# State-space products moved from POOL to DVE, the gated norm's root to ACT, the eighth chunk of x in a buffer of its own

**Profiler page.** How to read it: one execution, slowest core, us unless ns; L and a number is a source line. 1 busy time by engine, 2 the same in 40 slices (tenths; PEclk the granted TensorE clock), 3 DMA queues, 4 the chain that set the end, 5 groups by cost and what they waited for, 6 DMA issues and landing times.

```text
span 1691.2 us, 25498 instructions; the slowest of 8 cores (1687.4 to 1691.2 us)
## 1 busy us (share of the span) xinstructions
PE 1644.6 (97%) x9562; PEld 889.5 (53%) x9562; DVE 710.0 (42%) x1328; ACT 398.3 (24%) x763; POOL 189.2 (11%) x357
## 2 busy tenths in 40 slices
PE   4999999999899999999999999999999999999997
PEld 3887775444467667445444444444444444444443
DVE  4587667777765555547212111221112112111235
ACT  4543224667532222012110001110011100011013
POOL 1121113555400000000000000000000000000000
PEclk9999999999999999999999999999999999999999
DMA  9876424424184154662743545443544443544423
GB/s 229 204 160 126 90 47 73 76 51 74 26 176 73 33 96 79 172 100 39 126 79 57 81 70 100 75 75 51 100 75 75 75 75 63 96 78 79 84 68 157
DMA packets 23002, 154.78 MB, mean 92 GB/s; under 512 B 2560, under 2 KB 2816, under 8 KB 5568
## 3 DMA queue, kind: packets, MB, share of 16 engines
q0 software_dynamic: 17552, 124.66, 41.9%
q1 hardware_dynamic: 5328, 28.48, 4.9%
HBM read 260.54 MB, written 8.39 MB: 159 GB/s over the span
## 4 chain that ended last, share of the span: by engine, by line
PE 93%; DVE 2%; issue 2%; ACT 1%; DMA 1%; POOL 0%; DVEq 0%; ACTq 0%; POOLq 0%
PE psum L519 91%; PE psum L522 2%; DVE arena L549 1%; DMA arena<-w_v 1%; ACT arena L540 1%; DVE arena L558 1%; POOL arena L549 0%; DVE arena L553 0%; ACT L540 0%; DVEq L378 0%; DVEq L397 0%; POOL arena L553 0%; DVE arena L562 0%; ACTq L397 0%; POOLq L397 0%
## 5 line engine op out<-in xcount | busy, mean ns | idle before, releaser
L519 PE MATMUL psum<-arena 128*128 128x512 bf16 (+3 forms) x8826 | 1613.5, 344 | 15.8 <-DVE arena L549 6.5
L519 PEld LDWEIGHTS psum<-arena 128*128 128x128 bf16 x8826 | 844.9, 98 | 760.6 <-issue 28.7
L549 DVE TENSOR_TENSOR arena<-arena 128x512 bf16<-128x512 f32 (+6 forms) x341 | 164.7, 489 | 383.6 <-ACT arena L540 373.7
L540 ACT ACTIVATE arena<-psum 128x512 f32<-128x512 f32 (+4 forms) x234 | 130.6, 567 | 792.4 <-PE psum L519 771.0
L549 DVE TENSOR_TENSOR arena<-arena,psum 128x512 f32<-128x512 f32 x190 | 129.9, 686 | 375.2 <-PE psum L519 366.9
L540 ACT ACTIVATE arena<-arena 128x512 bf16<-128x512 f32 (+3 forms) x207 | 151.7, 744 | 377.6 <-DVE arena L549 200.2
L549 DVE TENSOR_TENSOR arena<-psum,arena 128x512 f32<-128x512 f32 (+5 forms) x251 | 176.4, 728 | 116.0 <-PE psum L519 93.6
L558 DVE SCALAR_TENSOR_TENSOR arena<-psum,arena 128x511 f32<-128x511 f32 (+2 forms) x164 | 111.5, 693 | 41.0 <-ACT arena L540 34.8
L540 ACT ACTIVATE arena<-psum,arena 128x128 f32<-128x128 f32 (+3 forms) x212 | 90.4, 540 | 101.2 <-PE psum L519 68.1
L549 POOL TENSOR_TENSOR arena<-arena 128x1 f32<-128x1 f32 (+4 forms) x128 | 88.8, 701 | 80.9 <-ACT arena L540 44.4
L558 DVE SCALAR_TENSOR_TENSOR arena<-arena 128x2 f32<-128x2 f32 (+3 forms) x191 | 70.6, 375 | 16.9 <-ACT arena L540 2.1
(11 more groups left out here) (20 smaller groups left out, 38.0 us busy)
## 6 DMA issues: line engine op xcount, KB each, us to landing
arena<-w_up POOLq DMA_DIRECT2D x32, 1024.0 KB, 10.9
arena<-w_down POOLq DMA_DIRECT2D x32, 1024.0 KB, 9.1
arena<-w_ret POOLq DMA_DIRECT2D x22, 1024.0 KB, 10.8
arena<-xm SPq DMA_DIRECT2D x16, 1024.0 KB, 10.3
arena<-w_xs POOLq DMA_DIRECT2D x8, 1024.0 KB, 13.1
arena<-w_out POOLq DMA_DIRECT2D x8, 1024.0 KB, 10.2
arena<-xp POOLq DMA_DIRECT2D x7, 1024.0 KB, 26.4
y<-arena SPq DMA_DIRECT2D x14, 512.0 KB, 2.7
```

What stands on the lines that cost most here:

```text
L519: P.op("pe", lambda e: e.matmul(R(out), lhsT=lhsT, rhs=rhs, start=start, stop=stop), [lhsT, rhs], [out], c, lat=163.0)
L540: P.op("act", lambda e: e.activation(out=R(out), in_=R(in_), func=func, **kw), ins, outs, c, lat=0.0, table=table)
L549: P.op(eng, lambda e: e.tensor_tensor(out=R(out), in0=R(a), in1=R(b), op=op), [a, b], [out], dcost(out, True, eng), lat=0.0)
```

**Timings so far.**

| | before |
|---|---|
| time, median of 3 runs | 1692.57 us (1691.65 to 1693.94) |
| profiled execution: time, span of its slowest core | 1692.72 us, 1691.2 us |
| PE busy | 1644.6 us, 97% |
| DVE busy | 710.0 us, 42% |
| ACT busy | 398.3 us, 24% |
| POOL busy | 189.2 us, 11% |

**Task.**

```python
def rmsnorm(x, w):
    return x * rsqrt(mean(x * x, -1) + EPS) * w

def ssd_chunked(x, dt, a, bmat, cmat):          # chunks of 128 tokens, 2 groups of 8 heads, 64 columns per head
    a_cs = cumsum(dt * a)                        # within a chunk
    L = exp(where(causal, a_cs[l] - a_cs[s], -inf))
    y_diag = ((C @ B.T) * L) @ (x * dt)
    states = B.T @ (x * dt * exp(a_cs[-1] - a_cs))
    state = exp(a_cs[-1]) * state + states       # from chunk to chunk
    return y_diag + (C @ state_before) * exp(a_cs)

def hybrid_mixer(h, ...):
    q, k, v, g, z, xbc, dt = split(h @ w_in)
    y_ret = headwise_rmsnorm(retention_chunkwise(rope(q), rope(k), v)) * ret_norm_w * silu(g)   # 4 heads of 256
    xs, bm, cm = split(silu(causal_conv4(xbc) + conv_b))
    y_ssd = ssd_chunked(xs, softplus(dt + dt_bias), -exp(a_log), bm, cm) + d_skip[:, None] * xs
    y_ssd = y_ssd * silu(z)
    y_ssd = rmsnorm_per_group(y_ssd, ssd_norm_w)                                                # 2 groups of 512
    return concat(y_ret, y_ssd) @ w_out

h = x + hybrid_mixer(rmsnorm(x, norm_mix_w), ...)
h = h + square(relu(rmsnorm(h, norm_mlp_w) @ w_up)) @ w_down
return rmsnorm(h, norm_final_w)                  # x is (4, 2048, 2048) float32
```

**Patch.** In a chunk of the state-space units POOL did four products or sums of 512 columns: D times x, its sum with the state's output, the scaled x for the state (`xcd`) and the decay of the state. Now it does D times x alone, early, into one of two buffers (`skipr`); the sum, `xcd` and the decay are DVE's. The root of the gated norm in `fin` is Ln and Exp on ACT in place of a Newton iteration of small DVE operations. The decay exponents are spread over heads by a selecting weight for each head (four matmuls of 128 columns) in place of four masked copies on DVE and one matmul of 512 columns. At the start the eighth chunk of x has a buffer of its own (in the slot that held the fifth weight), the two first main chunks are loaded later, and the values' evacuations wait behind the squares of later chunks. The hunks of the constants' layout and of the host's constants are left out.

```diff
@@ -26,16 +26,16 @@
 TABLE_NS = 1350.0
-BEGIN = "w12w345w6w"
+BEGIN = "w12w345w6w7"
 WINDOW = {"A": 8, "B": 1, "C": 3, "L": 1, "T": 1, "Y": 1}
...
-B_ROW, B_SEL, B_END = 0, 4096, 4096 + 512
+B_ROW, B_SEL, B_END = 0, 1024, 1024 + 2048
 
@@ -576,15 +576,15 @@
     pos_s = off[0]
-    spread = alloc([8, 4, 128], BF16)
+    SEL = alloc([16, 128], BF16)
     kv2 = at(pos_s, [2, 8, 256], BF16)
-    SEL = alloc([4, 128], BF16)
+    skipr = Ring([alloc([512], F32) for _ in range(2)])
     SM = alloc([8, 8, 16], F32)
-    xD = alloc([512], F32)
+    asp = alloc([1024], BF16)
+    Sst = alloc([2, 512], F32)
     raw = alloc([12, 2, 3], F32)
...
     htmp = alloc([12, 3], F32)
-    Sst = alloc([2, 512], F32)
     Sstb = alloc([2, 512], BF16)
@@ -690,9 +689,7 @@
 
-    freeq.pop()
-    xst.append(at(slotpos[5], [2048], F32))
-    xst.append(xst[0])
+    xst += [at(slotpos[freeq.pop()], [2048], F32) for _ in range(2)]
     load_x(0, xp, xst[0])
@@ -733,27 +730,23 @@
 
-    last = []
+    last, squares = [], []
 
...
         xs_ = xst[c]
-        act(xb[c % 2], xs_, AF.Square, scale=2048.0 ** -0.5, accum=ss)
+        squares.append(act(xb[c % 2], xs_, AF.Square, scale=2048.0 ** -0.5, accum=ss))
         act(ss, ss, AF.Ln, bias=epsc, table="exp")
...
         ts(xb[c % 2], xs_, ss, None, ALU.mult)
-        if c == 0:
-            last.append(load_x(7, xp, xs_, "pool"))
-            feed(1)
-        if c == 6:
-            freeq.append(5)
+        if c > 5:
+            freeq.append(11 - c)
+            last.append(len(P.recs))
             feed(1)
...
             dma("pool", p_sin.rearrange("p a b -> p (a b)"), rope_p[:, 1, :])
-        if c == 4 or c == 5:
-            load_x(c - 4, xm, xs_, "sp", last)
         transpose16(xb[c % 2], nw, lambda hf: xnP[:, hf * 8:hf * 8 + 8, c * 128:(c + 1) * 128], "T")
@@ -803,7 +796,11 @@
             for c in (2 * pr, 2 * pr + 1):
-                v0_chunk(xnP, c, lambda src, c=c: act(vtok_p[0][:, c, :], src, AF.Copy, scale=kdcol(0, c)))
+                def behind(src, c=c):
+                    i = act(vtok_p[0][:, c, :], src, AF.Copy, scale=kdcol(0, c))
+                    P.recs[i]["deps"].add(squares[min(7, c + 1 + (c > 0))])
+
+                v0_chunk(xnP, c, behind)
         else:
@@ -936,6 +933,8 @@
         norm_p(c)
+    for c in range(2):
+        load_x(c, xm, xbuf[c], "sp", last[:1])
     for c in range(8):
@@ -948,6 +947,7 @@
     group0[4]()
+    dma("pool", asp[96:128, :], cstb[96:128, B_ROW:B_ROW + 1024])
     dtP()
@@ -982,8 +982,6 @@
     mid = alloc([1024], BF16)
-    spot(pos_x + 8192)
-    asp = alloc([1024], BF16)
     spot(pos_t)
@@ -1058,7 +1056,9 @@
                 p = bank("L")
-                mm(p, SEL[:, g * 2 + q, :], spread[:, c].rearrange("p j t -> p (j t)"), True, True)
+                for hh in range(4):
+                    h = g * 8 + q * 4 + hh
+                    mm(p[:, hh * 128:(hh + 1) * 128], SEL[:, h, :], asp[:, c * 128:(c + 1) * 128], True, True)
                 for hh in range(4):
@@ -1082,6 +1082,8 @@
             act(xt, pX[:, 0:640], AF.Copy)
+            xD = skipr()
+            tt(v3(xD), v3(xt[:, 0:512]), dskc[:, g * 8:(g + 1) * 8].unsqueeze(2).to_broadcast([128, 8, 64]), ALU.mult, "pool")
             pC = bank("B")
@@ -1090,20 +1092,19 @@
             mm(pYo, CT[par][:, tsl], Sstb[:, g, :], True, True)
-            tt(v3(xD), v3(xt[:, 0:512]), dskc[:, g * 8:(g + 1) * 8].unsqueeze(2).to_broadcast([128, 8, 64]), ALU.mult, "pool")
             tt(v3(t1), v3(pYo), bh(EA, c, g), ALU.mult)
-            tt(t1, t1, xD, ALU.add, "pool")
             pYd = bank("B")
...
                     mm(pYd[:, hh * 64:(hh + 1) * 64], M[:, hh, :], xt[:, hh * 64:(hh + 1) * 64], True, True)
-            tt(t1, t1, pYd, ALU.add)
+            tt(xD, xD, pYd, ALU.add)
+            tt(t1, t1, xD, ALU.add)
             if c < 7:
-                tt(v3(xcd), v3(xt[:, 0:512]), bh(DTDS, c, g), ALU.mult, "pool")
+                tt(v3(xcd), v3(xt[:, 0:512]), bh(DTDS, c, g), ALU.mult)
                 pS = bank("B")
...
                 Sg = Sst[:, g, :]
-                tt(v3(Sg), v3(Sg), bh(CD, c, g), ALU.mult, "pool")
+                tt(v3(Sg), v3(Sg), bh(CD, c, g), ALU.mult)
                 tt(Sg, Sg, pS, ALU.add)
@@ -1116,7 +1117,9 @@
         def fin(c):
-            r = newton(yp["ss"], EPS, 2)
+            r = yp["ss"]
+            act(r, r, AF.Ln, bias=epsc, table="exp")
+            act(r, r, AF.Exp, scale=-0.5, table="exp")
             for k in range(2):
@@ -1283,11 +1286,8 @@
     weave((rest, 0.0, 0.95), (group0[5:6] + group0[7:] + ssdP(1), 0.0, 0.85), ([(lambda c=c: main_in(c)) for c in range(8)], 0.03, 0.85),
-          ([lambda: (dma("pool", SEL.rearrange("p h n -> p (h n)"), cstb[:, B_SEL:B_END]), dtM())], 0.9, 0.9), (prod(0), 0.9, 1.0))
-    dma("pool", spread[96:128].rearrange("p c j t -> p (c j t)"), cstb[96:128, B_ROW:B_SEL])
-    a3 = asp.rearrange("p (c t) -> p c t", c=8)
-    for j in range(4):
-        ts(spread[0:96, :, j, :], a3[0:96], hm[0:96, j:j + 1], None, ALU.mult)
+          ([dtM], 0.9, 0.9), (prod(0), 0.9, 1.0))
+    dma("pool", SEL.rearrange("p h n -> p (h n)"), cstb[:, B_SEL:B_END])
     for i in range(len(units) - 1):
```

More of the change, by code:

```diff
@@ L18 @@
 XW = 1024
-ARENA = 212736
+ARENA = 212480
 NSLOT = 6
@@ L35 @@
 C_NW, C_NMW, C_MIXW, C_CW, C_CB, C_DTB, C_ALOG, C_DSK = 0, 16, 32, 48, 96, 108, 124, 140
-C_KDP, C_KD, C_EPSR, C_FLAG, C_EPS, C_ID, C_SMALL = 156, 188, 192, 196, 197, 204, 332
-C_HM, C_DMASK, C_TRI, C_STRI, C_ONES, C_END = 200, 332, 844, 972, 1100, 1228
-B_ROW, B_SEL, B_END = 0, 4096, 4096 + 512
+C_KDP, C_KD, C_EPSR, C_FLAG, C_EPS, C_ID, C_SMALL = 156, 188, 192, 196, 197, 200, 328
+C_DMASK, C_TRI, C_STRI, C_ONES, C_END = 328, 840, 968, 1096, 1224
+B_ROW, B_SEL, B_END = 0, 1024, 1024 + 2048
 class V:
@@ L539, in act @@
             c += 190.0
-        P.op("act", lambda e: e.activation(out=R(out), in_=R(in_), func=func, **kw), ins, outs, c, lat=0.0, table=table)
+        return P.op("act", lambda e: e.activation(out=R(out), in_=R(in_), func=func, **kw), ins, outs, c, lat=0.0, table=table)
     def dcost(out, two, eng="dve"):
@@ L606, in build_program @@
     cb, dtb, abc, dskc = cv(C_CB, 12), cv(C_DTB, 16), cv(C_ALOG, 16), cv(C_DSK, 16)
-    hm = cv(C_HM, 4)
     kdp, kd, epsr, flag, epsc = cv(C_KDP, 32), cv(C_KD, 4), cv(C_EPSR, 4), cv(C_FLAG, 1), cv(C_EPS, 1)
@@ L1453, in _consts @@
     blk, tok = np.arange(16), np.arange(1024) % 128
-    cstb[96:112, B_ROW:B_SEL] = np.tile(np.where(tok[None, :] // 8 < blk[:, None], -30000.0, 0.0), (1, 4))
-    cstb[96:112, B_SEL:B_END] = np.tile(np.arange(128)[None, :] // 8 == blk[:, None], (1, 4))
+    cstb[96:112, B_ROW:B_ROW + 1024] = np.where(tok[None, :] // 8 < blk[:, None], -30000.0, 0.0)
+    cstb[96:112, B_SEL:B_SEL + 2048] = np.tile(np.arange(128)[None, :] // 8 == blk[:, None], (1, 16))
     for h in range(16):
         for r in range(3):
-            cstb[32 * r + h, B_SEL + h // 4 * 128:B_SEL + (h // 4 + 1) * 128] = 1.0
-            cst[32 * r + h, C_HM + h % 4] = 1.0
+            cstb[32 * r + h, B_SEL + h * 128:B_SEL + (h + 1) * 128] = 1.0
     return rope_p, rope_m, cst, cstb
```

**Outcome.** Run time stayed within half a per cent, down by 0.48%.

| | before | after |
|---|---|---|
| time, median | 1694.32 us (6 runs) | 1684.47 us (1682.91 to 1687.65, 6 runs) |
| ratio of after to before | | 0.9952, 95% interval 0.9941 to 0.9963 |
| profiled execution: span of the slowest core | 1691.2 us | 1681.8 us |

The kernel became faster by 0.48%, about 8.1 us (0.0048 x 1692.6). The ratios leave out executions that took some per cent longer (two of the six of before), while the medians have all, so that a ratio is not the quotient of the medians.

The account below looks back on a forecast made before the run. TensorE was taken to bound the kernel nearly everywhere, with VectorE and POOL holding the chain in the state-space units. 4 to 5 us of idle time plus 0 to 0.5 us at the start gave 1692.6 - 4.6 = 1688.0 us, range 1681.5 to 1694.5.

Parts of the forecast that it names:

- the shorter path: State-space units: state's decay and sum of outputs fall from 1.40 to 0.70 us each, `xcd` from 1.16 to 0.70 us.
- VectorE's total load nearly unchanged: State-space units: VectorE gains 30.8 us of products, gives up Newton steps and masked copies, unsized; total taken as nearly unchanged.
- the danger that the prediction named: State-space units: VectorE keeps most of 30.8 us, becomes the limit, ACT adds table loads; 1697 us, chance of slower 0.20.
- Two readings that were right by luck: VectorE's operations: own ones shorter with POOL quiet (1.01 against 0.73 us on one line); a moved product about 0.70 us.
- The 0.70 us for a moved product: State-space chunks: VectorE does a product that POOL did in 1.40 or 1.16 us in about 0.70 us.
- The Newton steps and the copies as relief: VectorE gives up Newton steps of eight norms and four masked copies ahead of the first exponents; no size given.
- ACT's table loads as a danger: State-space units: ACT's Ln and Exp add table loads, part of the slower case of 1697 us, chance of slower 0.20.
- The start: Start of the kernel: eighth chunk of x only comes earlier while DMA is full; about 0 to 0.5 us.
- The step that was off: Three stretches of the state-space units: 4 to 5 of TensorE's 10.4 us of idle time come back.
- the term: State-space units: 4 to 5 of 10.4 us idle come back through the shorter path, most of it hidden behind projections.

**Why the prediction was right, and what it sized wrongly.**

**The main cause.** The change is faster because three products per chunk of the state-space units leave POOL. With these products moved alone, with their two buffers, and nothing else of the change, the kernel took 0.9948 of the time of before (0.9931 to 0.9965); the whole change takes 0.9952 (0.9941 to 0.9963). Nothing else in the change adds anything that these intervals show. The early D times x with its two buffers, which came along in that run, shows no gain by itself: a kernel that has it, with the three products on POOL and the Newton steps on VectorE, took 1.0039 of the time of before. But the moved products, though enough, are not the only way to most of the gain. With them back on POOL and all else of the change kept the kernel took 0.9965 (0.9949 to 0.9980).

**How it acts.** Between 242 and 800 us TensorE's waits for VectorE fall from 8.2 to 2.3 us. The prediction saw the shorter path: a product of 1.40 or 1.16 us on POOL becomes one of 0.68 to 0.78 us on VectorE in the mean, and VectorE's waits for POOL's products are gone (8.3 us before; after, 0.7 us of waits for other work of POOL). It saw less of a second way: POOL, while it works, holds up VectorE. With unused products put on POOL at the places of the old ones, so that nobody waited for them, the kernel took 1.0007 of the time of before (0.9996 to 1.0018), and the whole gain was gone. In that run VectorE's sums with one operand in PSUM kept their 0.68 us, while its product of 1024 columns with both operands in SBUF went from 1219 to 1360 ns and that of 512 bf16 columns from 684 to 825 ns. The Trainium skill, "SBUF — State Buffer", section "Who interferes with whom", says that a VectorE instruction with two SBUF inputs contends with a GpSimd instruction that reads SBUF, and that one with at most one SBUF input, outside the modes that use two ports, doesn't. These rows agree, with 670 to 690 ns for sums with one operand in PSUM in before, after and the run with the load, and with a product on two SBUF operands that takes 0.68 us at one place of the kernel before and 1.43 us at another, where it starts while POOL works.

**VectorE's total load nearly unchanged.** Right as a number: 185.6 us busy between 250 and 500 us before, 190.9 us after. It isn't what decides. With the products moved alone VectorE is busy for 201.9 us and the gain is the same, so the danger that the prediction named, VectorE as the new limit through 30.8 us of added load, did not come.

**Two readings that were right by luck.** The prediction expected VectorE's own operations to be shorter with POOL quiet, because one line took 1.01 us at one place and 0.73 us at another. VectorE's timeline shows two different operations there (start us, us): the 0.73 us are a product of 509 columns with an operand in PSUM, the 1.01 us the last part of a product of 1024 columns on SBUF.

```profile
318.78 0.73 DVE L558 SCALAR_TENSOR_TENSOR arena<-psum,arena 128x509 f32<-128x509 f32 x1
...
321.33 2.40 DVE L558 SCALAR_TENSOR_TENSOR arena<-arena 128x1024 bf16<-128x1024 f32 x3
```

What was expected did come about: the products of 1024 columns took 1431 ns in the mean before and 1219 ns after. The 0.70 us for a moved product were likewise read from an operation with an operand in PSUM, while the moved ones have both in SBUF; they take 0.68 to 0.78 us in the mean.

**The Newton steps and the copies as relief.** The prediction counted on both. With the Newton steps put back into the kernel after, the ratio was 0.9945 (0.9928 to 0.9962): no loss. With the copies put back the stretch from the end of the prefix to the MLP grew by 2.0 us of 552 (3.1 us at equal clock), though hardly by the copies' own time, and the one time of 1683.67 us shows no loss. The Newton steps mattered only where POOL was busy: with the products back on POOL, the root on ACT kept that stretch at 555.9 us, and with the Newton steps back as well it was 567.4 us, 11.5 us more, of which a part is a lower granted clock, against 0.7 us more with the products on VectorE. Moving the products and moving the root overlap in what they gain, and the change does both; they don't add up.

**ACT's table loads as a danger.** They came, 27 in the whole kernel against 21, 7.7 us more on ACT, and cost nothing that shows: after and the same kernel without ACT's root take the same time.

**The start.** The prediction gave the eighth chunk's own buffer 0 to 0.5 us. In the profiled execution of after the last prefix matmuls start at 241.7 us against 241.8 us before: nothing. But five further kernels with the new start have them at 239.9 to 240.4 us, and the one with the old start at 241.6 us. So the start may be worth 1 to 2 us, more than was predicted; the intervals of the times are too wide to show it.

**The step that was off is a size.** Of 10.4 us of TensorE's idle time in three stretches, 4 to 5 us were to come back, and 1688.0 us to result. In those stretches 5.9 us came back, over the state-space units 7.4 us of 13.2, and the time fell by 8.1 us to 1684.47 us, inside the range of 1681.5 to 1694.5. The likely reason, argued and not shown, is that the term priced the path alone and took the contention as a small correction of VectorE's load.

**What stays open.** With both the products on POOL and the Newton steps on VectorE, but the rest of the change kept, the kernel is slower than before (1.0039, 1.0024 to 1.0054). VectorE's products of 512 columns on two SBUF operands take 1305 ns in the mean there, against 784 ns before, and one is held up for as long as POOL works without a pause, so that it takes 3.58 us. Which of the early D times x with its two buffers, the split matmuls and the new order brings this about was not tried, nor was the root on ACT alone in the kernel before. How the gain divides between waits for POOL and VectorE's longer operations is not settled either: the run with the unused load shows that the second alone can cost as much, with more work on VectorE than before had.

**What to carry to other kernels.**

In this kernel work on POOL beside a busy VectorE had two prices: its own duration where someone waited for it, and what it added to VectorE's operations on two SBUF operands, which shows as a wide range of durations for one shape. In another kernel both can be looked for. To see the second without the first, add POOL work that nobody reads. And here two remedies for one contention didn't add up: undo each alone and both together before crediting either. Compare a few microseconds only between cores of the same granted clock.

**What the runs showed of the hardware.**

A sum of 512 columns on VectorE with its second operand in PSUM took 670 to 690 ns, in before, after and the run with unused load on POOL. With both operands in SBUF one of 512 columns took up to 1.43 us in before and 3.58 us in the kernel with both the products on POOL and the Newton steps on VectorE. Here is a collision in the kernel before: two POOL products that take 2.75 us from 302.83 us on, and a VectorE product that starts among them and takes 1.43 us. Another of its shape, which starts 0.36 us ahead of POOL's next product, takes 0.68 us (POOL's timeline, then VectorE's: start us, us).

```profile
302.83 2.75 POOL L549 TENSOR_TENSOR arena<-arena 128x512 f32<-128x512 bf16 x2 [0.46 <-ACT arena L540]
...
327.01 1.23 POOL L549 TENSOR_TENSOR arena<-arena 128x512 f32<-128x512 f32 x1 [2.58 <-ACT arena L540]
```

```profile
304.70 1.43 DVE L549 TENSOR_TENSOR arena<-arena 128x512 f32<-128x512 f32 x1 [1.02 <-ACT arena L540]
...
326.65 0.68 DVE L549 TENSOR_TENSOR arena<-arena 128x512 f32<-128x512 f32 x1
```

The granted clock differs from core to core in one execution: with 0.97 in two slices of 50 us the same stretch of the kernel before took 562.0 instead of 558.7 us, and with 0.97 in one slice that of after took 552.0 instead of 550.6 us. The 3.3 us are a good third of the 8.1 us that the change gained. In steps of 2 us the clock on the slowest core of before is 0.50, the lower of TensorE's two levels, from 376 to 378 us and from 462 to 464 us, and 1.00 again from 380 and 466 us; TensorE had been idle for 1.5 of the 4 us up to 376 us and for 2.0 of the 4 us up to 460 us.
